# Router and last stage of a hybrid encoder layer merged into their neighbours, with a one-hot product for the first expert rows

### What does this kernel compute?

```python
x = LN(alpha*x + HybridMixer(x))
x = LN(alpha*x + CrossAttn(x, mem))
x = LN(alpha*x + MoE(x))

def moe_ffn(x, w_router, b_router, w_gate, w_up, w_down):
    expert, gate = group_limited_route(xt, w_router, b_router)   # sigmoid scores, best group of 4, top 2 in it
    # each expert's tokens are listed in blocks of 128 rows
    xb = xpad[buf_tok].reshape(n_blocks, MOE_BLOCK, d)
    def expert_block(args):
        xblk, e = args
        hid = silu(xblk @ w_gate[e]) * (xblk @ w_up[e])
        return hid @ w_down[e]
    yb = lax.map(expert_block, (xb, block_expert))
    y = segment_sum(yb * buf_g[:, None], buf_tok)                # weighted sum of a token's two rows
```

### What does the change do?

The router becomes part of the `xa` block of `dense_and_norm`: it is handed in as functions that each engine runs at the end of that block. The layer norm of both uses of `dense_and_norm` takes fewer operations, and its last step is done in halves. SyncE loads the first expert's gate and up weights right after the products, and ScalarE and GpSimd split them during the router. The first expert's rows come from a product of `xres` with one-hot rows. TensorE gets 60 and 30 products of constants into bank 7, whose content nobody reads. The prefix sum over experts is made with a mask. The last stage moves into the expert block, its sums of rows and squares go to ScalarE and its offset to GpSimd for three of the four tiles.

```diff
-        def dense_and_norm(tag, before, scale, split_x, sync_part):
+        def dense_and_norm(tag, before, scale, split_x, sync_part, after_pe=None, after_act=None, after_pool=None, after_dve=None):
...
+                        def product(u):
+                            n, h = u // 2, u % 2
+                            if u >= 4:
+                                pe.wait_ge(z_done, u - 3)
+                            for k in range(KT):
+                                if n == 0:
+                                    pe.wait_ge(m_lo, k + 1)
+                                    pe.wait_ge(v_lo[h], k + 1)
+                                c = slice(n * P, (n + 1) * P)
+                                for m, (a, b) in enumerate(((mhi, whi[h]), (mhi, wide[h][1]), (mlo, whi[h]))):
+                                    ins = nc.tensor.matmul(psum[u % 4][:, :], a[:, k, c], b[:, k, :], start=(k + m == 0), stop=(k == KT - 1 and m == 2))
+                            ins.then_inc(prod, 1)
+
+                        def turned(n):
                             for a in range(2):
                                 u = 2 * n + a
+                                pe.wait_ge(x_done, u + 1)
                                 if u >= 4:
-                                    pe.wait_ge(t_done, u - 3)
+                                    pe.wait_ge(z_done, u + 1)
                                 for k in range(4):
-                                    ins = nc.tensor.transpose(psum[4 + u % 4][:, k * P:(k + 1) * P], xres[:, n, (4 * a + k) * P:(4 * a + k + 1) * P], ident)
+                                    ins = nc.tensor.transpose(psum[(4 + u) % 8][:, k * P:(k + 1) * P], xres[:, n, (4 * a + k) * P:(4 * a + k + 1) * P], ident)
                                 ins.then_inc(t_psum, 1)
+
+                        for u in range(2 * NT - 1):
+                            product(u)
+                        turned(0)
+                        product(2 * NT - 1)
+                        turned(1)
+                        turned(2)
+                        if after_pe:
+                            after_pe(pe, t_done, turned)
+                        else:
+                            turned(3)
...
+                        def z_half(n, h):
+
+                            u = 2 * n + h
+                            c = slice(h * F, (h + 1) * F)
+                            dve.wait_ge(prod, u + 1)
+                            nc.vector.scalar_tensor_tensor(out=xres[:, n, c], in0=psum[u % 4][:, :], scalar=scale, in1=xres[:, n, c], op0=ALU.mult, op1=ALU.add).then_inc(z_done, 1)
+                            dve.wait_ge(z_done, u + 1)
+                            nc.vector.bn_stats(stats[:, n, h, :], xres[:, n, c]).then_inc(nsem, 1)
+
+                        def norm(n):
+
+                            dve.wait_ge(nsem, n * 4 + 2)
+                            nc.vector.bn_aggr(mv[:, n, :], stats[:, n, :, :].rearrange("p h c -> p (h c)")).then_inc(nsem, 1)
+                            dve.wait_ge(nsem, n * 4 + 3)
+                            nc.vector.tensor_scalar(var[:, n:n + 1], mv[:, n, 1:2], LN_EPS, None, ALU.add).then_inc(rs_in, 1)
+                            nc.vector.scalar_tensor_tensor(out=xres[:, n, :], in0=xres[:, n, :], scalar=mv[:, n, 0:1], in1=rows[:, 0, :], op0=ALU.subtract, op1=ALU.mult).then_inc(nsem, 1)
+                            dve.wait_ge(nsem, n * 4 + 4)
+                            dve.wait_ge(rs_out, n + 1)
+                            for h in range(2):
+                                c = slice(h * F, (h + 1) * F)
+                                nc.vector.scalar_tensor_tensor(out=xres[:, n, c], in0=xres[:, n, c], scalar=rs[:, n:n + 1], in1=rows[:, 1, c], op0=ALU.mult, op1=ALU.add).then_inc(x_done, 1)
...
+                            z_half(n, 0)
+                            if n == NT - 1:
+                                x_lo(0)
+                            z_half(n, 1)
+                            norm(n)
+                        for n in range(1, NT):
+                            x_lo(n)
+                        if after_dve:
+                            after_dve(dve)
...
-        dense_and_norm("xa", 1, 1.0, False, load_router)
-        end_phase()
...
+            def router_loads(sp_, x_done, prod):
+                sp_.dma_start(rw[:, :, :], t["router_w"].rearrange("(k p) e -> p k e", p=P)).then_inc(router_in, 16)
+                sp_.dma_start(rb[:, :], t["router_rows"]).then_inc(router_in, 16)
+                sp_.wait_ge(prod, 2 * NT)
+                for part in range(2):
+                    load_expert(sp_, w[0], 0, part, first_in[0][part])
+                for n in range(NT):
+                    sp_.wait_ge(x_done, 2 * n + 2)
+                    sp_.dma_start(x2_dram[n * P:(n + 1) * P, :], xres[:, n, :]).then_inc(x2_st, 16)
+                load_expert(sp_, w[1], 1, 0, first_in[1][0])
+                load_expert(sp_, w[0], 0, 2, first_in[0][2])
+                for part in (1, 2):
+                    load_expert(sp_, w[1], 1, part, first_in[1][part])
+                sp_.wait_ge(x2_st, 16 * NT)
...
+                pe.wait_ge(router_in, 32)
+                for n in range(NT - 1):
+                    logits(n)
+                turned(NT - 1)
+                logits(NT - 1).then_inc(lg_psum, 1)
+
...
+                def idle_products(count):
+
+                    for _ in range(count):
+                        nc.tensor.matmul(psum[7][:, 0:P], upper_, ones, start=True, stop=True)
+
+                idle_products(60)
+                pe.wait_ge(oh_done, 1)
+                nc.tensor.matmul(rank, upper_, sel[:, 0:(NT + 1) * NE], start=True, stop=False)
+                for m in range(NT):
+                    ins = nc.tensor.matmul(psum[1][:, (m + 1) * NE:(NT + 1) * NE].rearrange("p (n e) -> p n e", e=NE), ones,
+                                           R[:, 12, m, :].unsqueeze(1).to_broadcast([P, NT - m, NE]), start=False, stop=(m == NT - 1))
+                ins.then_inc(rk_psum, 1)
+
+                idle_products(30)
+                pe.wait_ge(first_oh, 1)
+                for a in range(2):
+                    for k in range(4):
+                        for n in range(NT):
+                            ins = nc.tensor.matmul(psum[5 + a][:, k * P:(k + 1) * P], xres[:, n, (4 * a + k) * P:(4 * a + k + 1) * P], oh0[:, n, :], start=(n == 0), stop=(n == NT - 1))
+                    ins.then_inc(x0_psum, 1)
...
+            def router_act(act):
+                act.wait_ge(lg_psum, 1)
+                nc.scalar.activation(R[:, 0], psum[4][:, 0:NT * NE].rearrange("p (n e) -> p n e", n=NT), ACT.Exp, scale=-1.0).then_inc(e_done, 1)
+                for part in range(2):
+                    act.wait_ge(first_in[0][part], 16)
+                    for c in range(CH):
+                        nc.scalar.activation(chunk(whi[1 - part], c), chunk(w[0][:, part], c), ACT.Copy).then_inc(w0_hi, 1)
+                for a in range(2):
+                    act.wait_ge(x0_psum, a + 1)
+                    nc.scalar.activation(xghi[:, 4 * a:4 * a + 4, :], v3(psum[5 + a][:, :]), ACT.Copy).then_inc(x0_hi, 1)
+
+            def router_pool(pool, prod):
+                for part in range(2):
+                    for c in range(CH):
+                        pool.wait_ge(w0_hi, part * CH + (c + 1))
+                        nc.gpsimd.tensor_tensor(chunk(wlo[0][:, part], c), chunk(w[0][:, part], c), chunk(whi[1 - part], c).bitcast(f32), ALU.subtract).then_inc(w0_lo, 1)
+
...
+                link(V.tensor_tensor(over3[:, :, :], cnt.unsqueeze(2).to_broadcast([P, NE, 3]), thr[:, 1:4].unsqueeze(1).to_broadcast([P, NE, 3]), ALU.is_gt))
+                link(V.tensor_reduce(E16[:, 0], over3[:, :, :], AX.X, ALU.add))
+                link(V.tensor_tensor(upto_n[:, :, :], upto[:, :, :], E16[:, 0].unsqueeze(1).to_broadcast([P, NE, NE]), ALU.mult))
+                inc = E16[:, 3]
+                link(V.tensor_reduce(inc, upto_n[:, :, :], AX.X, ALU.add))
+                link(V.tensor_tensor(E16[:, 5], inc, E16[:, 0], ALU.subtract))
+                link(V.scalar_tensor_tensor(out=E16[:, 7], in0=E16[:, 5], scalar=float(P), in1=E16[:, 1], op0=ALU.mult, op1=ALU.add))
+
...
+                link(V.tensor_tensor(one[:, 8], one[:, 6], one[:, 7], ALU.min))
+                link(V.tensor_tensor(oh0[:, :, :], one[:, 8].unsqueeze(2).to_broadcast([P, NT, P]), cst[:, K_SLOT:K_SLOT + P].unsqueeze(1).to_broadcast([P, NT, P]), ALU.is_equal))
+                dve.sem_inc(first_oh, 1)
...
+                for a in range(2):
+                    dve.wait_ge(x0_hi, a + 1)
+                    nc.vector.tensor_tensor(xglo[:, 4 * a:4 * a + 4, :], v3(psum[5 + a][:, :]), xghi[:, 4 * a:4 * a + 4, :].bitcast(f32), ALU.subtract).then_inc(x0_done, 1)
...
+            dense_and_norm("xa", 1, 1.0, False, router_loads, router_pe, router_act, router_pool, router_dve)

         end_phase()
...
-                    pe_rows(pe, main, 0, 0, 0)
```

(143 more changed lines are left out.)

313 lines of the change are left out of this document (123 added, 190 removed).

### What does the profiler show before the change?

The page is one execution under the profiler, slowest core; times in us unless marked ns, Lnnn a source line. Parts: engine busy times, 40 slices in busy tenths (PEclk is TensorE's granted clock), DMA queues, the critical chain, the costliest instruction groups (busy, mean ns, idle before and its releaser), DMA issues. The chain is left out here.

```text
span 1724.6 us, 25812 instructions
## 1 busy us (share of the span) xinstructions
PE 1558.1 (90%) x9732; PEld 1302.7 (76%) x9748; DVE 1001.9 (58%) x1485; ACT 695.6 (40%) x1221; POOL 311.1 (18%) x244
## 2 busy tenths in 40 slices
PE   8999799996999999999899998889987499999970
PEld 8999688885877777777688886777867378888860
DVE  4433356775556666653444335633263589999976
ACT  3222233432344444444322224134341267777742
POOL 0333114541334334433000000000000000000002
PEclk8999899998999999999999999989997599999995
DMA  7332112220211111112333336053103789999923
GB/s 243 88 79 74 50 49 73 73 62 12 74 50 51 50 51 50 49 43 58 123 98 96 90 95 223 9 196 98 49 2 140 263 299 399 400 400 399 399 100 146
DMA packets 219729, 228.59 MB, mean 133 GB/s; under 512 B 9600, under 2 KB 165376, under 8 KB 219520
## 3 DMA queue, kind: packets, MB, share of 16 engines
q1 hardware_dynamic: 216192, 214.89, 38.1%
q0 software_dynamic: 3456, 12.58, 2.0%
HBM read 211.20 MB, written 16.25 MB: 132 GB/s over the span
## 5 line engine op out<-in xcount | busy, mean ns | idle before, releaser
L258 PE MATMUL bank<-xres_lo,ring_lo 128*128 128x512 f32 x1088 | 410.5, 414 | 5.0 <-DVE ring_lo L246 5.0
L258 PEld LDWEIGHTS bank<-xres_lo,ring_lo 128*128 128x128 f32 x1088 | 206.4, 190 | 49.6 <-DVE ring_lo L246 5.4
L258 PE MATMUL bank<-xT_lo,ring_lo 128*128 128x512 f32 x448 | 176.5, 394 | 0.0
L258 PE MATMUL bank<-m_yhi,ring_lo 128*128 128x512 f32 x384 | 122.9, 394 | 6.1 <-DVE yT_lo L1592 6.1
L241 ACT ACTIVATE ring_lo<-ring 128x1024 fp32r<-128x1024 f32 x80 | 84.3, 1057 | 93.5 <-PE bank L258 90.2
L246 POOL TENSOR_TENSOR ring_lo<-ring,ring_lo 128x1024 fp32r<-128x1024 f32 x36 | 85.9, 2385 | 152.6 <-ACT ring_lo L241 152.6
L273 PE MATMUL bank<-ring_lo,xres_lo 128*128 128x256 f32 x384 | 109.6, 285 | 0.0
L246 DVE TENSOR_TENSOR ring_lo<-ring,ring_lo 128x1024 fp32r<-128x1024 f32 x44 | 54.2, 1236 | 74.1 <-ACT ring_lo L241 73.6
L258 PEld LDWEIGHTS bank<-xT_lo,ring_lo 128*128 128x128 f32 x448 | 85.3, 190 | 11.7
L258 PE MATMUL bank<-yT_lo,ring_lo 128*128 128x512 f32 (+1 forms) x256 | 94.0, 367 | 0.0
L258 PEld LDWEIGHTS bank<-m_yhi,ring_lo 128*128 128x128 f32 x384 | 72.8, 190 | 22.7 <-issue 6.3
(11 more groups left out here) (444 smaller groups left out, 3873.2 us busy)
## 6 DMA issues: line engine op xcount, KB each, us to landing
ring<-in_mix_w_in SPq DMA_DIRECT2D x104, 512.0 KB, 3.9
yT<-in_moe_w_gate SPq DMA_DIRECT2D x8, 2048.0 KB, 11.8
yT<-in_moe_w_up SPq DMA_DIRECT2D x8, 2048.0 KB, 12.7
yT<-in_moe_w_down SPq DMA_DIRECT2D x8, 2048.0 KB, 11.6
w<-in_moe_w_gate SPq DMA_DIRECT2D x8, 2048.0 KB, 12.4
w<-in_moe_w_up SPq DMA_DIRECT2D x8, 2048.0 KB, 13.0
w<-in_moe_w_down SPq DMA_DIRECT2D x8, 2048.0 KB, 11.4
expert_rows<-e_ye SPq DMA_DIRECT2D x16, 512.0 KB, 9.4
```

Of the source, the lines that this page charges most:

```text
L258: ins = nc.tensor.matmul(psum[j % 2][:, 0:cols], a, b[:, k, :], start=(k + m == 0), stop=(k == KT - 1 and m == 2))
```

### How long did it take before?

| | before |
|---|---|
| time, median of 3 | 1724.71 us (1724.1 to 1724.92) |
| profiled execution, its own time | 1726.58 us |
| its span in the profile | 1724.6 us |
| TensorE matmul busy | 1558.1 us (90%) |
| VectorE busy | 1001.9 us (58%) |
| ScalarE busy | 695.6 us (40%) |
| GpSimd busy | 311.1 us (18%) |
| mean granted TensorE clock | 0.944 |

### What was expected?

The router was taken as bound by a serial chain leaving TensorE waiting 63.5 us, the expert loop by busy TensorE; 18.5 (router and clock) + 15 (last stage) + 4 (norm, loop tail) = 37.5 us gave 1687 us, range 1677 to 1697.

### What happened to the run time?

New time over old: 0.9913, so faster.

| | before | after |
|---|---|---|
| time, median of 4 | 1724.47 us | 1709.39 us (1708.19 to 1710.77) |
| ratio to before, 95% interval | | 0.9913 (0.9896 to 0.993) |
| span in the profile | 1724.6 us | 1708.6 us |
| its own time of the profiled execution | 1726.58 us | 1710.46 us |
| TensorE matmul busy | 1558.1 us (90%) | 1575.1 us (92%) |

The gain is 15.1 us; 37.5 us were forecast. TensorE is busier than before, with the constants among its work, and that is no gain in itself.

What follows compares the result with a forecast made beforehand.

Steps and rivals of the forecast that it cites:

- The router's other terms: Router: logits done near 1322 us, ranks near 1337, one-hot products end near 1352, list and barrier near 1357; 16 us gained.
- The last stage: After the expert loop: gathers start about 5 us sooner and VectorE's work falls 10 us, together 15 us.
- the barrier: Last stage: without the barrier the gathers start about 5 us sooner.
- less VectorE work: Last stage: VectorE's work falls to about 19.5 us, 10 us less.
- The clock term: Start of the expert loop: first expert products at full clock give 2.5 us.
- the loop's tail: End of the expert loop: the reordered tail gives 1 us.
- The constants: Router, TensorE: 60 products take about 14 us against a wait of 8.65 us, costing more than it; 30 take 7 us.
- the way to the other side: Half clock through constants and one-hot products delays first expert about 14 us; GpSimd, ScalarE pace last stage; near 1728 us; slower 0.02.
- The new norm in the first use of the block: First use of the dense_and_norm block: the new norm gives about 3 us.

### Why was the prediction wrong?

The direction was right, the size was not: 1687 us (1677 to 1697) was forecast, and the changed kernel took 1709.39 us, 15.1 us less than 1724.47 and not 37.5 us less.

**Main cause: GpSimd's new work holds VectorE's chain.** The change gives GpSimd the split of the first expert's weights, eight subtractions of 2.3 us, while VectorE chooses the experts. The forecast put what this does to VectorE at nothing, without a reason: it kept the choice at its durations of before (0.17 to 0.19 us for an operation on 16 elements), so that only the constants set when the ranks start. In the changed kernel eight of these operations take 2.27 us each, one per subtraction of GpSimd. With the subtractions left out (ScalarE writes zeros in place of their results), the time from the last output product to the first expert product fell from 61.2 to 48.5 us, and the kernel took 1697.6 us. With the subtractions kept, and one operand of each operation of the choice moved to PSUM, it was 48.5 us as well, and the kernel, with nothing left out, took 1694.6 us. So what is held is a VectorE operation that reads two SBUF tensors, while one of GpSimd's wide subtractions runs. All of GpSimd's wide operations here read SBUF, so no run separates what a GpSimd operation must do to hold VectorE. The Trainium skill's page "SBUF — State Buffer", section "Who interferes with whom", states the rule: GpSimd's port pair is VectorE's second pair, an exclusive lock, and a VectorE instruction with two SBUF inputs contends for it with a GpSimd instruction that reads SBUF. The traces agree: 2.26 to 2.30 us per held operation against 2.3 us per subtraction.

**The router's other terms held to within 2 us each.** Counted from the end of the last output product, the sum had the logits end after 12 us, the ranks start after 27 us, the one-hot products end after 42 us and the first expert product start after 47 us. With GpSimd's subtractions left out the trace has 13.0, 28.6, 43.7 and 48.5 us. In the changed kernel the first expert product started after 61.2 us, 14 us late: 12.7 us are the hold, and 1.3 us are these terms. On the clock of the trace that product came at 1356.3 us, close to the 1357 us of the forecast, but that closeness is in part luck, since the output products had ended 2 us earlier than before.

**The last stage was mis-sized by 5 us, from the same cause.** Forecast was 15 us of gain: 5 us from the barrier, 10 us from less VectorE work. Measured was 9.9 us: 6.0 us between the last copy of an expert's output and the first weighing, 4.6 us from VectorE's work, and 0.6 us lost again behind it, in the last stores. GpSimd's additions of the norm's offset (2.3 to 3.0 us each) hold the fourth weighing (4.57 us for 2.6), the centring (2.26 for 1.27) and the last halves (3.41 for 1.42). VectorE's part, forecast at 19.5 us, took 24.8 us, and 19.6 us with these additions left out; the stage then took 32.6 us instead of 38.6 (48.5 before), and the kernel 1702.6 us. With both pieces of GpSimd work left out the kernel took 1690.4 us, 3 us from the forecast.

**The clock term, 2.5 us, came to less than 1 us.** The forecast had the first expert products at full clock. TensorE is idle for 3.13 us before them, the granted clock is 0.51 there (1366.0 to 1368.6 us), and the first nine take 0.63 us or more each and not 0.39, against twelve in the kernel before. Three fewer, 0.2 us each by the distance of their starts, are about 0.6 us (an estimate from these two traces); with the loop's tail, for which 1 us was forecast, the loop gained 1.4 us.

**The constants: the sizes were about right, the wait was not.** The change gives TensorE 60 and then 30 products of constants whose results nobody reads. The forecast said that the 60 take 14 us against a wait of 8.65 us, and so delay the ranks. They took 16.0 us, at half clock first, but the held chain made the wait longer than that, 25 us, so the 60 delayed nothing and only the 30 later ones did: without all constants the stretch from the last output product to the first expert product was 58.6 us instead of 61.2. With GpSimd's subtractions gone the step holds as forecast: without constants 41.7 us instead of 48.5, and the kernel took 1690.3 us instead of 1697.6. What they buy is small: the one-hot products take 7.3 us behind them and 9.25 us without them. So the way to the other side that the forecast named, the clock at half through the one-hot products, did not come; that GpSimd would eat into the last stage's gain did, but by holding VectorE and not by its own pace.

**The new norm in the first use of the block** and what follows it to the second use's last output product gave 2.3 us, where 3 us were forecast. No run takes this part by itself.

Of the 22.4 us that were missing, 14 lie in the router, 5 in the last stage, 2 in the loop and 0.7 in the first use; the rest is rounding, and that the profiled span fell by 16.0 us where the median time fell by 15.1.

### What carries over to other kernels?

Before work is handed to GpSimd "beside" a VectorE stage, list the VectorE operations of that stage with two SBUF inputs: each may wait out one full GpSimd instruction, so a serial chain of tiny operations is a bad neighbour for wide GpSimd operations (8 x 2.1 us here, of which 12.7 us were on the path). One operand in PSUM avoided it here, at the price of three copies of 0.22 us; ScalarE's copies of the same width, twice as many, left the chain at 0.17 to 0.19 us. An idle span of GpSimd was free capacity here only where VectorE was idle or read at most one SBUF tensor. Filler products for TensorE are worth it only up to the wait that is left: a chain that gets shorter turns them from free into delay.

### What did the runs show of the hardware that was not expected?

By the timelines the hold works both ways; no run tests this direction by itself. In the norm of the block with the output products GpSimd's power of a 128x1 tile took 0.54 us in the kernel before, and takes 1.5 us now that VectorE's new two-input operation (1.28 us) runs at the same time, in the timelines of GpSimd and VectorE of the changed kernel:

```profile
1309.54 1.52 POOL L1706 TENSOR_TENSOR xa_rs<-xa_var,half 128x1 f32<-128x1 f32 x1 [10.46 <-DVE xa_var L1734]
```

```profile
1309.37 1.28 DVE L1735 SCALAR_TENSOR_TENSOR xres<-xres,xa_mv,rows 128x1024 f32<-128x1024 f32 x1
1311.17 1.41 DVE L1740 SCALAR_TENSOR_TENSOR xres<-xres,xa_rs,rows 128x512 f32<-128x512 f32 x2 [0.52 <-POOL xa_rs L1706]
```

So root (GpSimd's power) and centring, which the new norm issues side by side, are served one after the other, and VectorE waits 0.52 us for the root. The last stage of the kernel before has both cases with the same operation, 0.57 us while VectorE was idle and 1.45 us while VectorE added two SBUF tensors:

```profile
1696.64 0.57 POOL L2439 TENSOR_TENSOR c_rs<-c_var,half 128x1 f32<-128x1 f32 x1 [1.03 <-DVE c_var L2464]
...
1701.81 1.45 POOL L2439 TENSOR_TENSOR c_rs<-c_var,half 128x1 f32<-128x1 f32 x1 [4.60 <-DVE c_var L2464]
```

```profile
1701.64 1.22 DVE L2473 TENSOR_TENSOR xres<-xres,mrows 128x1024 f32<-128x1024 f32 x1
```

TensorE's clock changed several times within the router. Busy time by stretch in the changed kernel (span, then PE, PEld, DVE, ACT, POOL busy, clock, DMA share, GB/s):

```profile
1310.00:1320.00 10.00, 9.31 (x66) 8.91 (x65) 3.04 (x8) 1.30 (x3) 1.05 (x1) 0.74 1.01 372
1320.00:1325.00 5.00, 5.00 (x25) 5.00 (x25) 4.23 (x5) 4.70 (x6) 3.45 (x2) 0.50 1.04 414
1325.00:1330.00 5.00, 5.00 (x46) 5.00 (x46) 4.93 (x3) 3.09 (x4) 5.00 (x3) 0.99 1.02 386
...
1340.00:1345.00 5.00, 0.00 (x0) 0.00 (x0) 4.25 (x21) 0.00 (x0) 0.10 (x1) 0.50 1.04 402
1345.00:1350.00 5.00, 4.96 (x23) 4.96 (x24) 3.22 (x13) 0.00 (x0) 0.00 (x0) 0.50 0.38 153
```

It fell to 0.50 (1.2 GHz) while TensorE ran the logits and the last transposes, 9.31 of 10 us busy; under the constants it rose to 0.99 and 1.00 (2.4 GHz); in the wait of 8.91 us it fell again, so what the 60 constants had gained was gone before the ranks began. The Trainium skill's page "TensorE: Matmul & The Clock Gate", section "What's actually happening", says that the clock is set by how busy the array has been recently. The trace agrees in the rise under the constants and in the fall in the wait (0.50 from 1340 to 1345 us, with no TensorE work). The busy time of a row does not tell the level by itself: in the kernel before the logits filled ten microseconds at 0.50.

```profile
1320.00:1330.00 10.00, 10.00 (x48) 10.00 (x48) 0.00 (x0) 0.00 (x0) 0.00 (x0) 0.50 1.00 343
```
